# A hybrid mixer layer on eight cores: the last stage's weights pass through a bf16 copy in DRAM

### Which function is being tuned?

```python
h = rmsnorm(x, norm_pre) * (1 + scale) + shift
hA, cA, bA, zA, qkv, zB, beta, alpha, gA, gB = split(h @ w_in)
yA = ((bA * conv3(cA * hA)) * silu(zA)) @ w_out_a           # branch A
q, k, v = split(silu(conv4(qkv)))                           # branch B, per head
o, S = gated_delta_rule(l2norm(q), l2norm(k), v, beta, alpha, state)
yB = (rmsnorm(o, onorm_w) * silu(zB)) @ w_out_b
merged = sigmoid(gA) * yA + sigmoid(gB) * yB
y = x + gate * rmsnorm(merged @ w_o, norm_post)
```

### What was edited?

Four DRAM scratch tensors are new, all bf16: w_gate's in eight parts, those of w_out_a, w_out_b and w_o in two parts each. At the first t0 of each half head u = 1 to 14 (j = 1), ahead of its waits, GpSimd issues one transfer from the float32 weights in DRAM to this scratch, with the cast: parts 0 to 7 are the eighths of w_gate (0.5 MB in bf16), parts 8 to 13 the halves of w_out_a, w_out_b and w_o (1 MB). The loads for the tail keep their places and read the scratch, bf16 to bf16. GpSimd waits for the copies ahead of each: for four of w_gate ahead of each gates load, for its one part ahead of each other load.

```diff
--- before.py
+++ after.py
@@ -447,6 +447,8 @@
     tail_q_p_d = dout("tail_q_p", [128, 24 * 3]); tail_q_s_d = dout("tail_q_s", [128, 24, 3, NS])
     S_p_d = dout("S_p", [8, 128, 128]); S_s_d = dout("S_s", [NS, 8, 128, 128])
     xbs_d = nc.dram_tensor("xbs_scratch", [4, 128, 8, 512], BF16).ap()
+    gw_b = nc.dram_tensor("gate_weights_bf16", [8, 128, 8 * 256], BF16).ap()
+    woa_b, wob_b, wo_bd = [nc.dram_tensor(n, [2, 128, 8 * 512], BF16).ap() for n in ("out_a_bf16", "out_b_bf16", "o_bf16")]
     gn_d = nc.dram_tensor("gn_scratch", [128, D], F32).ap(); gns_d = nc.dram_tensor("gns_scratch", [NS, D], F32).ap()
     za_d = nc.dram_tensor("za_scratch", [4, 128, 8, 512], BF16).ap()
     cbufq_d4 = cbufq_d.rearrange("p (a b c) -> p a b c", a=24, b=3); cbufa_d4 = cbufa_d.rearrange("p (a b c) -> p a b c", a=8, b=2)
@@ -927,6 +929,7 @@
 
         s_gw = [sem(f"gw_in{i}") for i in range(2)]; s_woa = [sem(f"woa_in{i}") for i in range(2)]; s_wob = [sem(f"wob_in{i}") for i in range(2)]
         s_b0 = sem("block0_in")
+        s_cgw = [sem(f"gate_weights_copied{i}") for i in range(2)]; s_cwo = [sem(f"{n}_copied{i}") for n in ("out_a", "out_b", "o") for i in range(2)]
         t_gw = arena_t[:, 0:8192].bitcast(BF16).rearrange("p (f x) -> p f x", f=8)
         t_ring = [arena_t[:, ring_off + i * 2048:ring_off + (i + 1) * 2048].bitcast(BF16).rearrange("p (k n) -> p k n", k=8) for i in range(3)]
         t_za0, t_xb0 = [arena_t[:, zp_off + i * 2048:zp_off + (i + 1) * 2048].bitcast(BF16).rearrange("p (k n) -> p k n", k=8) for i in range(2)]
@@ -1068,8 +1071,17 @@
                             g_.wait_ge(p_a.sem, p_a.at(2 * f - 1, f"p{j}1"))
                         g_.dma_start(out=wA[:, j], in_=wt3(w_bra[f, j])).then_inc(s_wA[j], 16)
 
+                def copy_part(n):
+
+                    if n < 8:
+                        g_.dma_start(out=gw_b[n], in_=w_gate[n]).then_inc(s_cgw[n // 4], 16)
+                    elif n < 14:
+                        k, i = (n - 8) // 2, n % 2
+                        g_.dma_start(out=(woa_b, wob_b, wo_bd)[k][i], in_=(w_out_a, w_out_b, w_o)[k][i]).then_inc(s_cwo[n - 8], 16)
+
                 def load_gates(i):
-                    g_.dma_start(out=t_gw[:, i * 4:i * 4 + 4, :], in_=w_gate[i * 4:i * 4 + 4].rearrange("f p x -> p f x")).then_inc(s_gw[i], 16)
+                    g_.wait_ge(s_cgw[i], 64)
+                    g_.dma_start(out=t_gw[:, i * 4:i * 4 + 4, :], in_=gw_b[i * 4:i * 4 + 4].rearrange("f p x -> p f x")).then_inc(s_gw[i], 16)
 
                 def load_out_b(i, G):
 
@@ -1078,7 +1090,8 @@
                     for s in range(2):
                         g_.wait_ge(p_p[s].sem, p_p[s].at(G // 2, "kq"))
                         g_.wait_ge(g_p[s].sem, g_p[s].at(G // 2, "qg"))
-                    g_.dma_start(out=t_ring[1 + i], in_=wt3(w_out_b[i])).then_inc(s_wob[i], 16)
+                    g_.wait_ge(s_cwo[2 + i], 16)
+                    g_.dma_start(out=t_ring[1 + i], in_=wt3(wob_b[i])).then_inc(s_wob[i], 16)
                 load_a(0, 0, 1, 3, 2)
                 load(1)
                 for s in range(2):
@@ -1104,6 +1117,8 @@
                             n, ch = u * 3 + JS.index(j), j * 8 + h
                             if j == JS[0] and u % 2 == 0 and 1 <= h < NH - 1:
                                 load(h + 1)
+                            if j == JS[0] and u >= 1:
+                                copy_part(u - 1)
                             g_.wait_ge(a_e.sem, a_e.at(u, f"e{j}1"))
                             if n >= 2:
                                 before_ = a_c[JS[(n - 2) % 3]]
@@ -1137,7 +1152,8 @@
                                 load_gates(0)
                                 g_.wait_ge(p_m.sem, p_m.at(h, "sp"))
                                 for i2 in range(2):
-                                    g_.dma_start(out=wts[i2][:], in_=wt3(w_out_a[i2])).then_inc(s_woa[i2], 16)
+                                    g_.wait_ge(s_cwo[i2], 16)
+                                    g_.dma_start(out=wts[i2][:], in_=wt3(woa_b[i2])).then_inc(s_woa[i2], 16)
                     elif kind == "S":
                         h = i
                         if h < NH:
@@ -1820,7 +1836,8 @@
             @block.gpsimd
             def _(g_):
                 for i in range(2):
-                    g_.dma_start(out=wo_b[i], in_=wt3(w_o[i])).then_inc(s_wo2[i], 16)
+                    g_.wait_ge(s_cwo[4 + i], 16)
+                    g_.dma_start(out=wo_b[i], in_=wt3(wo_bd[i])).then_inc(s_wo2[i], 16)
                 for u, (nb, fo) in enumerate(UNITS):
                     g_.wait_ge(d_m2.sem, d_m2.at(u, "b"))
                     if nb < 4:
```

### What does the profiler show before the change?

The page is one execution under the profiler, slowest core; times in us unless marked ns, Lnnn a source line. Parts: engine busy times, 40 slices in busy tenths (PEclk is TensorE's granted clock), DMA queues, the critical chain, the costliest instruction groups (busy, mean ns, idle before and its releaser), DMA issues. The chain is left out here.

```text
span 1303.4 us, 29019 instructions; the slowest of 8 cores (1289.5 to 1303.4 us)
## 1 busy us (share of the span) xinstructions
PE 1123.4 (86%) x9104; PEld 621.5 (48%) x9104; DVE 758.8 (58%) x1374; ACT 721.0 (55%) x1541; POOL 448.1 (34%) x724
## 2 busy tenths in 40 slices
PE   1355899999999999989898999999874999999996
PEld 1352345555545556555555555556541454444442
DVE  0452367887897986678776777778540113333335
ACT  1540257878787886667575667676731114333332
POOL 1211234535345446354554254545431111111110
PEclk9877999999999999989998999898866989999998
DMA  9974220301212120305032303130798411131113
GB/s 153 305 106 76 62 41 10 70 14 31 52 26 48 26 52 23 89 10 129 13 88 43 94 14 90 21 82 16 138 170 225 95 66 51 65 129 66 65 65 129
DMA packets 60132, 99.33 MB, mean 76 GB/s; under 512 B 14041, under 2 KB 40281, under 8 KB 56402
## 3 DMA queue, kind: packets, MB, share of 16 engines
q0 software_dynamic: 10352, 33.97, 16.5%
q1 hardware_dynamic: 49634, 63.52, 15.6%
HBM read 104.79 MB, written 27.11 MB: 101 GB/s over the span
## 5 line engine op out<-in xcount | busy, mean ns | idle before, releaser
L1357 PE MATMUL ps_B<-sb_hT,sb_arena 128*128 128x512 bf16 x1024 | 274.2, 395 | 25.5 <-DMA sb_arena<-w_bra 13.0
L1295 PE MATMUL ps_B<-sb_hT,sb_wt 128*128 128x512 bf16 x1024 | 269.9, 388 | 3.3 <-ACT sb_arena L1476 1.4
L1651 DVE SCALAR_TENSOR_TENSOR sb_arena<-sb_arena,sb_vecs 128x1024 f32<-128x1024 f32 x144 | 195.7, 1361 | 10.5 <-POOL sb_arena L1112 9.0
L63 ACT ACT_TABLE_LOAD x113 | 145.0, 1283 | 45.0 <-PE ps_B L1858 17.9
L1357 PEld LDWEIGHTS ps_B<-sb_hT,sb_arena 128*128 128x128 bf16 x1024 | 91.1, 100 | 122.4 <-issue 51.9
L1858 PE MATMUL ps_B<-sb_hT,sb_arena 128*128 128x512 bf16 (+1 forms) x640 | 127.3, 342 | 15.8 <-PEq L1014 15.8
L1913 DVE TENSOR_TENSOR sb_arena<-ps_B,sb_arena 128x512 f32<-128x512 f32 (+1 forms) x66 | 44.7, 678 | 146.5 <-PE ps_B L1858 123.4
L1295 PEld LDWEIGHTS ps_B<-sb_hT,sb_wt 128*128 128x128 bf16 x1024 | 89.3, 99 | 84.7 <-issue 13.6
L1601 ACT ACTIVATE sb_arena<-ps_B 128x256 bf16<-128x256 f32 x224 | 87.5, 397 | 52.1 <-PE ps_B L1404 51.5
L1890 ACT ACTIVATE sb_arena<-ps_B 128x512 bf16<-128x512 f32 (+1 forms) x66 | 38.8, 587 | 127.2 <-PE ps_B L1858 127.0
L1709 DVE CAST_PREDICATED sb_arena<-sb_mkb,ps_B 128x256 bf16<-128x256 uint16 x160 | 69.0, 432 | 56.9 <-PE ps_B L1414 56.2
(11 more groups left out here) (258 smaller groups left out, 2200.5 us busy)
## 6 DMA issues: line engine op xcount, KB each, us to landing
sb_arena<-xp SPq DMA_DIRECT2D x32, 512.0 KB, 11.4
sb_wt<-w_head POOLq DMA_DIRECT2D x8, 1024.0 KB, 9.3
sb_arena<-w_bra POOLq DMA_DIRECT2D x32, 256.0 KB, 4.7
S_s<-sb_arena SPq DMA_DIRECT2D x8, 1024.0 KB, 6.0
y_p<-sb_arena SPq DMA_DIRECT2D x16, 512.0 KB, 2.9
sb_arena<-ada_w POOLq DMA_DIRECT2D x6, 1024.0 KB, 16.3
za_scratch<-sb_arena SPq DMA_DIRECT2D x32, 128.0 KB, 2.3
xbs_scratch<-sb_arena SPq DMA_DIRECT2D x32, 128.0 KB, 2.0
```

Source lines behind the costliest of these rows:

```text
L63: self.act.preload_act_table_set(self.SETS[name])
L1295: ins = pe.matmul(out=B[0][:, :], lhsT=wt[:, k, j * 128:(j + 1) * 128], rhs=hT[:, k, t0:t0 + 512], start=(k == 0), stop=(k == 7))
L1357: ins = pe.matmul(out=B[1][:, :], lhsT=wA[:, j, k, :], rhs=hT[:, k, t0:t0 + 512], start=(k == 0), stop=(k == 7))
L1651: d_c[j].up(dve.scalar_tensor_tensor(out=acc, in0=pres[j][:, t:t + HW], scalar=vecs[:, V_CB + t * 24 + ch:V_CB + t * 24 + ch + 1], in1=acc ...
```

### What were the times without the change?

| | |
|---|---|
| time, median of 3 runs | 1301.71 us (1301.18 to 1302.21) |
| the profiled run | 1305.12 us |
| its span, slowest core (6) | 1303.4 us; the cores from 1289.5 to 1303.4 |
| TensorE busy | 1123.4 us (86%) |
| VectorE, ScalarE, GpSimd busy | 758.8, 721.0, 448.1 us |
| moved by GpSimd's queue (q0) | 33.97 MB, 16.5% of 16 engines' time |
| moved by Sync's queue (q1) | 63.52 MB, 15.6% |
| HBM | read 104.79 MB, written 27.11 MB |

### What was expected?

The tail was taken as TensorE-bound, its start delayed by a 15.8 us gap because casting loads filled the DMA engines. Gap -9.7 and copies +1.2 gave -8.5, so 1301.71 became 1293.2 us; range 1290.5 to 1303.

### Faster or slower?

New time over old: 0.994, so faster.

Before 1301.96 us and after 1295.05 us, medians of four runs each on one chip: ratio 0.994, with a 95% interval of 0.9921 to 0.996. The forecast was 1293.2 us and a gain of 8.5 us; measured is a gain of 6.9. The changed kernel was timed twice more beside the old one, on two other occasions: 1294.75 against 1299.72 (0.9969, 0.9958 to 0.9981) and 1293.31 against 1300.91 (0.9941, 0.9924 to 0.9958). The three gains are 6.9, 5.0 and 7.6 us. These medians are of all runs, also of the few in which the cores of one die show a lower granted clock (one of the four here, 1424.32 us at 0.79), which the ratios leave out and without which the three gains are 7.6, 4.7 and 7.7 us. The profiled run took 1295.69 us, and its slowest core is 1 (span 1294.2), not 6.

The account below looks back on a forecast made before the run.

Parts of the forecast that it names:

- The reload: Tail-weight loads from bf16 cost 2.70 us per MB instead of 6.56; 8.39 MB before the barrier fall from 55.0 to 22.6.
- The gap, "-9.7": Between the heads' last and the tail's first matmul: the first tail matmul moves from 998.54 to 988.85, removing 9.7 us.
- Late next is the chain of the last group itself: At the block's end the next limit is matmul, ln, rs, xo, store, barrier: 6.1 us from 982.73, untouched by the change.
- The copies' issues: Heads' stage: 14 issues of 0.60 us on GpSimd, mostly under idle time; two on the path, +1.2 us (bounds 0 to 11.6).
- the sign of trouble: Heads' stage: DVE waiting for t0 by more than 9.0 us would show the forecast wrong.
- The copies as transfers: Heads' stage: 14 DRAM-to-DRAM copies, 3.4 or 6.9 us of all engines each, delay nothing queued behind them; 0 us.
- the waits, 0: GpSimd's waits for copies ahead of the tail loads are all met before the first such load at 928.9; 0 us.
- Rival 3: Heads' stage: slow DRAM-to-DRAM copies at 20 GB/s block GpSimd's queue and delay w_bra loads; 1328 us; chance 0.05.
- Core 6 stays the slowest: Whole kernel: other cores gain as much or more; core 0 falls by 12.7 from 1297.1, so core 6 sets the time.
- The first: Rival: the gap closes only in part or part is lost elsewhere; gain 2.6 to 6 us, 1296 to 1299; chance 0.14.
- The second: Rival: no gain, the reload costs as much as the casting load, 55 us of engine time; 1301 +- 2.6; chance 0.07.
- the fourth: Rival: all 11.6 us of GpSimd's copy issues fall on the path in the heads' stage; 1304 us; chance 0.07.

Follow-up runs that it names:

- early_rest: Changed kernel keeping only 7 copies (first half of gates, w_out_a, first half of w_out_b); the other tail loads cast; 1297.52 us, 0.998 of the kernel before.
- late_two: Changed kernel keeping only 5 copies (second halves of gates and w_out_b); the other tail loads cast; 1295.02 us, 0.9945 of the kernel before.
- reload_only: Changed kernel without copies or waits for them; tail loads read bf16 zeros from DRAM; 1294.15 us, 0.9954 of the kernel before.
- drain_early: Changed kernel plus one GpSimd DRAIN behind the last head's sample factors, some 40 us before the end; 1292.91 us, 0.9931 of the kernel before.
- copies_only: Changed kernel with the 14 copies issued, but tail loads still casting from float32; 1302.49 us, 1.0028 of the kernel before.
- extra14: Changed kernel plus 14 tiny 4 KB GpSimd transfers, one behind each copy; 1300.38 us, one run.

### Why was the prediction nearly right, and which steps missed?

**The reload.** Right: 2.90 us per MB where 2.70 was taken, q0 busy 15.2 us (31 x 0.491) between 926 and 957, the issues of za and xb 0.32 us each. early_rest and late_two add which loads matter, a thing the forecast's timeline did contain (the second half of w_out_b "issued beside the xo store").

**The gap, "-9.7".** This term was mis-sized: the gap went from 15.31 to 8.37 on average, that is -6.9, and -7.4 by core 6 (15.8 to 8.37). The step that failed is "7.5 us would be removed; nothing more than 9.7 is to be had here, because 985.76 + 3.1 is the path of the data itself". It follows Sync's queue to the barrier and leaves out that all engines must arrive there. GpSimd arrives with a DRAIN of 5.05 us even before the change; on core 6 it starts with the last product, at 984.47, and ended at 989.52, under Sync's wait to 997.55, and cost nothing. With the 0.43 us to TensorE it allows a gap of 7.2 us and no less, which is what reload_only shows. "Late next is the chain of the last group itself ... 6.1 us" was therefore wrong: late next was the DRAIN. Of the 2.3 us missing (8.37 - 6.1), 1.15 are what the 14 copies add to it (reload_only against after), about 0.6 the DRAIN of the 45 others (7.23 - 6.60, the gap of reload_only against drain_early's), and 0.5 remain between drain_early and the forecast's chain. They are the last xb store: in drain_early it lands 2.8 us after its issue by mean over the cores (2.45 to 3.15), where the forecast took 2.0, and from its landing to TensorE it is 0.65 us where the forecast took 0.99 (from S_p's landing, which came 0.3 us before xb's).

**The copies' issues, "+1.2".** Also mis-sized: the heads' stage is 0.9 to 1.8 us longer with the copies (after three times, copies_only) and not longer without (reload_only). TensorE's idle time in it shows the same, +1.5 in after and +1.7 in copies_only. That would be between two and three of 14 issues at 0.60 us that cover didn't hide. extra14, whose 14 issues of 4 KB add another 1.5, speaks for it; that moving the copies behind t0 gave little of it back speaks against, so which t0 products or waits it goes through is not shown. VectorE's wait for t0 grew to 9.5 us from 9.0 only, which the forecast had named as the sign of trouble: it was too coarse a sign.

**The copies as transfers, 0, and the waits, 0.** Right as far as the waits show, but the landings were sized too short. The copies landed after 9.3 us and 10.4 to 15.5 us, not 3 to 8; w_head's landing went from 9.3 to 11.4 us and the xb stores' from 2.0 to 2.7. Nothing that stands behind them was near enough to feel it: TensorE's wait for w_bra is as before, and GpSimd never stands waiting for a copy. The Trainium skill (DMA: Bandwidth & Descriptors, section "Why a DMA increments its semaphore by 16 and not by 1") says that the engines used follow the slowest dimension of both patterns. By that rule a part of 128 rows runs wide, and the trace agrees in that 0.5 MB landed in 9.3 us, where the 20 GB/s of the earlier trace rows would have needed 26. Rival 3 is out.

**"Core 6 stays the slowest."** Wrong. Core 6 was the fastest of the profile after (1280.7 us), and in the profiles of the changed kernel and its variants the slowest was core 0, 1, 2, 3, 4, 5 or 7, never 6. The last matmul of the stage ends anywhere between 967.5 and 982.7 us, by core, in these two profiles (means 973.5 and 973.2). A forecast for the slowest core should be made with means: the spans have a mean of 1294.8 before and 1287.8 after, a difference of -7.0. Of it -6.9 is the gap, +1.8 the stage (854.9 to 856.7), +0.3 the tail; -2.1 lies in the opening, which the change doesn't touch and whose end, by the mean of the cores, lay anywhere from 116.5 to 118.7 in the profiles. Without that last term, which I take for spread, the change is worth 5 us by these profiles, and the three measured gains, 5.0, 6.9 and 7.6, lie at it and above it. That the forecast of 8.5 came as near as it did is luck in part: its term for the gap is 2.8 us too large and the one for the copies too small, and the opening gave 2.1 of that back.

**The rivals.** The first (gains of 2.6 to 6 us) holds in part: its causes, a late S_p and 3 us of issues, are there in small, and 5 us lies in its range, but its main price, the loads of za and xb behind a full queue, is absent. The second is excluded by the earlier trace rows against 49.1% in the same stretch, the third by the landings, the fourth by copies_only, whose whole loss is 0.15% to 0.41%, 3.6 us and not 11.6.

### What carries over to other kernels?

When one wait at a barrier is removed, list when every engine arrives there, the ones whose last instruction stands in no view included: the next limit may already be running underneath, and an idle time equal to a hundredth on all cores is the sign of such a fixed cost. GpSimd paid here for each of its transfers again when the block ended, so a DRAIN placed in its idle time, far from loads in flight, is worth trying. Judge a change of few microseconds by terms averaged over the cores, since the slowest core is drawn anew in each run.

### What did the runs show of the hardware?

- GpSimd's DRAIN took 1.37 us with no transfer issued since the one before (1.26 of them a product under way), and 5.05, 5.46, 5.62, 6.20 and 7.34 us with 45, 50, 52, 59 and 73: some 82 ns for each, the same for 4 KB as for 0.5 to 1 MB.
- A DRAIN also waited for the landing of GpSimd's transfers in flight: 7.5 to 12.2 us behind loads that don't cast, 23.5 to 26.7 us behind loads that do. It then ended 1.89 us after the last landing with 45 transfers, 2.17 with 52, 2.46 with 59.
- A copy with a cast between DRAM tensors, 128 long rows, landed in 9.3 us (0.5 MB) and 10.4 to 15.5 us (1 MB), medians on core 1.
- The same bytes into SBUF cost 6.56 us of all 16 engines per MB with the cast and 2.90 without.

Open: why extra14's stage is 4.7 us longer, by which path the copies lengthen the stage, and whether copies behind t0 are free.
